# Modulation panels computed in the input projection, and a cache ring that is allocated early and filled ahead

**Profiler page.** How to read it: one execution, slowest core, us unless ns; L and a number is a source line. 1 busy time by engine, 2 the same in 40 slices (tenths; PEclk the granted TensorE clock), 3 DMA queues, 4 the chain that set the end, 5 groups by cost and what they waited for, 6 DMA issues and landing times. The chain is left out here.

```text
span 2292.2 us, 54953 instructions
## 1 busy us (share of the span) xinstructions
PE 1980.9 (86%) x24267; PEld 1370.0 (60%) x24267; DVE 587.9 (26%) x1474; ACT 402.2 (18%) x1101; POOL 71.6 (3%) x130
## 2 busy tenths in 40 slices
PE   6979577777689999989897786899999999999975
PEld 4755355555557777656566774666776676666633
DVE  2023244444520000123155533311112111111103
ACT  2004233333310000011132310211111111011102
POOL 0000010110000000000000000000010000000001
PEclk9998788998989999989998668999999999999987
DMA  8329699999582323085521030998999898879894
GB/s 266 128 75 387 191 342 279 340 329 277 207 293 74 110 74 128 0 282 183 155 74 33 13 90 7 344 394 328 372 383 373 334 367 329 326 275 382 332 408 168
DMA packets 265433, 541.59 MB, mean 236 GB/s; under 512 B 27509, under 2 KB 74674, under 8 KB 265196
## 3 DMA queue, kind: packets, MB, share of 16 engines
q1 hardware_dynamic: 250374, 490.26, 60.5%
q0 software_dynamic: 13088, 45.49, 5.8%
q10 hardware_dynamic: 1734, 2.32, 0.4%
HBM read 523.28 MB, written 14.75 MB: 235 GB/s over the span
## 5 line engine op out<-in xcount | busy, mean ns | idle before, releaser
L2461 PE MATMUL PS<-moe_ring,moe_X 128*32 128x256 f32 (+1 forms) x5760 | 310.2, 366 | 24.4 <-DMA moe_ring<-in_moe_w 18.1
L2461 PEld LDWEIGHTS PS<-moe_ring,moe_X 128*32 128x32 f32 x5760 | 192.2, 111 | 126.6 <-issue 19.1
L2481 PE MATMUL PS<-moe_ring,moe_HT 128*32 128x256 f32 x4224 | 258.0, 380 | 2.0 <-DVE moe_Y L2734 1.7
L1034 PE MATMUL PS<-H,ffn_ring 128*128 128x320 f32 x704 | 191.7, 436 | 3.5 <-ACT H L238 3.5
L2461 PE MATMUL PS<-moe_ring,H 128*32 128x256 f32 (+1 forms) x3456 | 184.8, 365 | 4.6 <-issue 4.6
L2481 PEld LDWEIGHTS PS<-moe_ring,moe_HT 128*32 128x32 f32 x4224 | 142.8, 111 | 66.0 <-issue 5.7
L1034 PEld LDWEIGHTS PS<-H,ffn_ring 128*128 128x128 f32 x704 | 135.0, 192 | 60.0 <-issue 4.9
L2616 ACT ACTIVATE moe_silu<-PS 128x128 f32<-128x128 f32 (+1 forms) x144 | 38.7, 269 | 659.0 <-PE PS L2461 659.0
L2461 PEld LDWEIGHTS PS<-moe_ring,H 128*32 128x32 f32 x3456 | 116.2, 111 | 63.7 <-issue 7.6
L413 PE MATMUL PS<-H,w_ring 128*128 128x320 f32 x512 | 144.9, 446 | 10.8 <-DMA w_ring<-in_w_in_even 5.6
L741 PE MATMUL PS<-ident,KV 128*128 128x128 f32 x832 | 119.5, 301 | 36.6 <-DMA KV<-in_cache_win_kv 22.7
(11 more groups left out here) (486 smaller groups left out, 2005.7 us busy)
## 6 DMA issues: line engine op xcount, KB each, us to landing
moe_ring<-in_moe_w SPq DMA_DIRECT2D x168, 1024.0 KB, 9.9
moe_ring<-in_moe_w SPq DMA_DIRECT2D x40, 2048.0 KB, 15.9
ada_ring<-in_ada_w SPq DMA_DIRECT2D x24, 2048.0 KB, 14.5
KV<-in_cache_win_kv SPq DMA_DIRECT2D x80, 512.0 KB, 16.2
KV<-in_cache_moba_kv SPq DMA_DIRECT2D x64, 512.0 KB, 14.4
KV<-in_cache_moba_kv POOLq DMA_DIRECT2D x64, 512.0 KB, 10.2
ffn_ring<-in_ffn_w SPq DMA_DIRECT2D x14, 2048.0 KB, 12.0
moe_ring<-in_moe_w SPq DMA_DIRECT2D x32, 512.0 KB, 7.6
```

What stands on the lines that cost most here:

```text
L1034: mm = pe.matmul(PS[:, 2 * (f % 2) + w, 0:TOK], RING[:, (n + w) % R, k, m * P:(m + 1) * P], rhs[:, k, :], start=(k == 0), stop=(k == KT - 1))
L2461: mm = pe.matmul(PS[32 * j:32 * j + 32, i % 2, 0:2 * w].rearrange("p (a n) -> p a n", a=2), X[:, k, UNIT * u:UNIT * (u + 1)], RING[:, slot ...
L2481: mm = pe.matmul(PS[32 * g:32 * g + 32, 3, 0:256], HT[:, i % 2, 32 * j:32 * j + 32], rows[:, 256 * g:256 * (g + 1)], start=(j == 0), stop= ...
```

**Starting point.**

| | before |
|---|---|
| time, median of 3 runs | 2298.69 us (2294.56 to 2300.51) |
| the profiled execution's own time | 2293.76 us |
| span of the profile | 2292.2 us |
| TensorE matmuls busy | 1980.9 us (86%) |
| first and last TensorE matmul of the projection | 44.3 to 150.6 us |
| prompt attention | 166.4 to 251.3 us |
| sample attention | 260.3 to 629.6 us |
| DMA, mean over the span | 236 GB/s |

**Task.**

```python
def trunk(x, c, mixers, ffns, norm_g, ada_w, ada_b, final_g):
    for layer in range(DEPTH):
        mod = jnp.dot(jax.nn.silu(c), ada_w[layer]) + ada_b[layer]
        sh1, sc1, g1, sh2, sc2, g2 = jnp.split(mod[:, None, :], 6, axis=-1)
        out, st = mixers[layer % 2](rmsnorm(x, norm_g[layer, 0]) * (1.0 + sc1) + sh1)
        x = x + g1 * out
        x = x + g2 * ffns[layer % 2](rmsnorm(x, norm_g[layer, 1]) * (1.0 + sc2) + sh2)

def even_project(h):
    p = jnp.dot(h, w_in_even)            # 1024 -> 3072 columns: q, k, v of mixers A and B

def even_prompt(h):
    qa, ka, va, qb, kb, vb = even_project(h)
    return even_output(dilated_prompt(qa, ka, va), moba_prompt(qb, kb, vb), h)

def even_sample(h):
    qa, ka, va, qb, kb, vb = even_project(h)
    k_all = jnp.concatenate([cache_win_kv[:, :, 0], ka], axis=1)      # 2048 cached rows per sample
    v_all = jnp.concatenate([cache_win_kv[:, :, 1], va], axis=1)
    return even_output(dilated_sample(qa, k_all, v_all, 2048),
                       moba_sample(qb, kb, vb, cache_moba_kv, page_table), h)
```

**Patch.**

- The twelve modulation panels are taken out of prompt attention and put into the input projection: after every second tile one multiply and the turn of the panel before; their loads stand between the loads of the weight panels. Two scalings that used them move too. PSUM bank 5 holds the products, bank 6 the turned ones, so the tiles have five banks instead of seven; the modulation ring has three slots instead of four.
- The ring of cached rows is allocated before the storing of the new rows, and all its six slots are requested in that phase by GpSimd: the far rows of the first two pairs of samples.
- Sample attention takes its items in another order, with those six first (after the new rows of each pair), and the pairs 0 and 1 in halves.
- TensorE no longer waits for the constants at the start of sample attention, only before the first output; ScalarE takes its exponential between its two copies of turned keys instead of after both.

```diff
-    def project_phase(w, c0, cols, R, rhs, evac, split, ring=None, afterwards=..., norm=None, mean=None):
+    def project_phase(w, c0, cols, R, rhs, evac, split, ring=None, afterwards=..., norm=None, mean=None, ada=None, norms_ahead=()):
...
+                asked = 0
                 for n in range(ring.loaded, len(panels)):
                     if n >= R:
                         sp.wait_ge(tile_done, upto[n - R])
                     ring.load(sp, n)
+                    if ada and n:
+                        for a in range(asked, min(asked + (2 if n > 1 else 1), ada.N)):
+                            ada.load(sp, a)
+                            asked = a + 1
+                if ada:
+                    for a in range(asked, ada.N):
+                        ada.load(sp, a)
...
                     last.then_inc(tile_done, 1)
+                    if ada and g % 2:
+                        ada.multiply(pe, g // 2)
+                        if g > 1:
+                            ada.turn(pe, g // 2 - 1)
...
+        ada = Modulation([(0, n) for n in range(4, AN_)] + [(1, n) for n in range(4)], (5,), ((6, 0),), R=3)
+        project_phase(w, c0, cols, R, H, evac, split, norm=Norm(which, bank), ada=ada, norms_ahead=(1, 2))
...
+    class CacheRing:
+        SLOTS = 6
+        def __init__(self, stack):
+            self.KV = stack.enter_context(nc.sbuf_tensor("KV", [P, self.SLOTS, 2, 2, 2, 512], F32, side="right"))
...
+            far, later = [(0, p) for p in range(1, FAR_TILES // 2 + 1)], [(1, 1), (1, 2), (0, 4), (1, 3), (1, 4), (0, 5), (1, 5), (1, 6), (1, 7), (1, 8)]
...
+            self.items = [(b, m, p) for b in range(2) for m, p in [(0, 0), (1, 0)] + far]
+            self.items += [(b, m, p) for b in range(2) for m, p in later]
+            self.items += [(b, m, p) for b in range(2, NB // 2) for m, p in whole]
...
     def kv_rows_phase(QKV, NAT, cache):
...
+            @block.gpsimd
+            def _(gp):
+                for j in range(cache.SLOTS):
+                    cache.load_window(gp, j, cache.landed_odd)
...
     def prompt_attention_phase(QKV, NAT):
-        ada, LAG = Modulation([(0, n) for n in range(4, AN_)] + [(1, n) for n in range(4)], (6,), ((7, 0),)), 3
...
-                    if 0 <= n - LAG < ada.N:
-                        ada.multiply(pe, n - LAG)
...
-                    if 0 <= n - LAG - 1 < ada.N:
-                        ada.turn(pe, n - LAG - 1)
...
     sample attention, TensorE:
-                pe.wait_ge(consts_in, 80)
     sample attention, ScalarE:
-                    if n < N and n in RING:
-                        copy_keys(act, copy, n, 0, kt_s)
+                    if n in RING:
+                        copy_keys(act, copy, n, 0, 0, kt_s)
                     if 0 <= n - 1 < N:
                         exp(n - 1)
+                    if n in RING:
+                        copy_keys(act, copy, n, 1, 0, kt_s)
+                    if 0 <= n - 1 < N:
                         probabilities(n - 1)
```

More of the change, by code:

```diff
@@ L375, in arrived, with project_phase @@
                 pe.wait_ge(self.panel_in[n % self.R], 16 * (n // self.R + (n % self.R > 0)))
-    def project_phase(w, c0, cols, R, rhs, evac, split, ring=None, afterwards=lambda sp: None, norm=None, mean=None):
+    def project_phase(w, c0, cols, R, rhs, evac, split, ring=None, afterwards=lambda sp: None, norm=None, mean=None, ada=None, norms_ahead=()):
         ring = ring or Panels(w, c0, cols, R)
@@ L384, in project_phase @@
         upto = [sum(1 for t in tiles if t[0] <= n) for n in range(len(panels))]
-        banks = [b for b in range(8) if not (norm and b == norm.bank or mean and b == mean.bank)]
+        taken = [each.bank for each in (norm, mean) if each] + (list(ada.product_banks) + [b for b, _ in ada.places] if ada else [])
+        banks = [b for b in range(8) if b not in taken]
         B = len(banks)
@@ L415, in _ @@
                     last.then_inc(tile_done, 1)
+                    if ada and g % 2:
+                        ada.multiply(pe, g // 2)
+                        if g > 1:
+                            ada.turn(pe, g // 2 - 1)
                     if mean and g >= 2:
                         mean.add(pe, g - 2)
+                if ada:
+                    ada.turn(pe, ada.N - 1)
                 if mean:
@@ L433, in _ @@
                         evac(dve, chain, g, PS[0:width, banks[g % B], 0:TOK], width).then_inc(out_v, 1)
+                    if ada and g % 2 and g > 1:
+                        ada.add(dve, g // 2 - 1)
+                if ada:
+                    ada.add(dve, ada.N - 1)
+                    for which in norms_ahead:
+                        ada.scales(dve, chain, which)
                 if mean:
@@ L444, in _ @@
                         evac(act, None, g, PS[0:width, banks[g % B], 0:TOK], width).then_inc(out_s, 1)
+                        if ada:
+                            ada.copy(act, g // 2)
                     if mean:
@@ L468, in gated_residual, with norm_and_project @@
         return evac
-    def norm_and_project(which, bank, w, c0, cols, R, evac, split, afterwards=lambda sp: None):
-        project_phase(w, c0, cols, R, H, evac, split, None, afterwards, Norm(which, bank))
-    def kv_rows_phase(QKV, NAT):
+    def norm_and_project(which, bank, w, c0, cols, R, evac, split):
+        ada = Modulation([(0, n) for n in range(4, AN_)] + [(1, n) for n in range(4)], (5,), ((6, 0),), R=3)
+        assert 2 * ada.N == cols // P and split
+        project_phase(w, c0, cols, R, H, evac, split, norm=Norm(which, bank), ada=ada, norms_ahead=(1, 2))
@@ new lines, in hybrid_step, with load_window, landed, signals @@
+    class CacheRing:
+        SLOTS = 6
+        def __init__(self, stack):
+            self.KV = stack.enter_context(nc.sbuf_tensor("KV", [P, self.SLOTS, 2, 2, 2, 512], F32, side="right"))
+            self.landed_first = [nc.alloc_semaphore(name=f"kv_in{i}") for i in range(self.SLOTS)]
+            self.landed_odd = [nc.alloc_semaphore(name=f"kv_odd_in{i}") for i in range(self.SLOTS)]
+            self.far = io["cache_win_kv"][:, 0:FAR_TILES * 256].rearrange("b (i m r) a h e -> b i m r (a h e)", m=16, r=16)
+            self.near = io["cache_win_kv"][:, FAR_TILES * 256:PAST].rearrange("b (i p) a h e -> b i p (a h e)", p=P)
+            far, later = [(0, p) for p in range(1, FAR_TILES // 2 + 1)], [(1, 1), (1, 2), (0, 4), (1, 3), (1, 4), (0, 5), (1, 5), (1, 6), (1, 7), (1, 8)]
+            whole = [(0, 0), (1, 0), (0, 1), (1, 1), (1, 2), (0, 2), (1, 3), (0, 3), (1, 4), (0, 4), (1, 5), (0, 5), (1, 6), (1, 7), (1, 8)]
+            assert 2 * len(far) == self.SLOTS and FAR_TILES == 6 and TILES_A == 10 and NPAGE == 16
+            self.items = [(b, m, p) for b in range(2) for m, p in [(0, 0), (1, 0)] + far]
+            self.items += [(b, m, p) for b in range(2) for m, p in later]
+            self.items += [(b, m, p) for b in range(2, NB // 2) for m, p in whole]
+            self.keyed = [n for n, (b, m, p) in enumerate(self.items) if p]
+        def load_window(self, eng, j, landing):
+            b, m, p = self.items[self.keyed[j]]
+            for s in range(2):
+                for x in range(2):
+                    t = 2 * (p - 1) + x
+                    src = self.far[2 * b + s, t, :, 0:8] if t < FAR_TILES else self.near[2 * b + s, t - FAR_TILES]
+                    eng.dma_start(self.KV[:, j % self.SLOTS, s, x].rearrange("p a n -> p (a n)"), src).then_inc(landing[j % self.SLOTS], 16)
+        def landed(self, j, odd):
+            def signals(i):
+                if i < self.SLOTS:
+                    return 64 if odd else 0
+                return 32 if self.items[self.keyed[i]][1] == 1 else 0 if odd else 64
+            return sum(signals(i) for i in range(j % self.SLOTS, j + 1, self.SLOTS))
@@ L477, in kv_rows_phase @@
+    def kv_rows_phase(QKV, NAT, cache):
         R = 4
@@ L535, in _ @@
                 sp.dma_start(BIAS[:], io["prompt_bias"]).then_inc(bias_in, 16)
-                for n in range(ada.N):
-                    ada.load(sp, n)
             @block.tensor
@@ L596, in _ @@
                         dve.tensor_scalar(S[:, s, P:384], S[:, s, P:384], rden[:, s, 1:2], None, ALU.mult).then_inc(normed, 1)
[L597 to L600, removed]
             @block.scalar
@@ L612, in _ @@
                                        accum_out=denom[:, s, 1:2]).then_inc(exped, 1)
-                    if 0 <= n - LAG < ada.N:
-                        ada.copy(act, n - LAG)
                     if 1 <= n <= N:
@@ L626, in _, with sample_attention_phase @@
                         act.activation(H[lo:lo + 64, 4 * m + h // 2, 0:SEQ], PS[lo:lo + 64, 4 + a % 2, 0:SEQ], ACT.Copy).then_inc(stored, 1)
-    def sample_attention_phase(QS, NATS):
-        SLOTS = 6
-        KV = sb("KV", [P, SLOTS, 2, 2, 2, 512])
+    def sample_attention_phase(QS, NATS, cache):
+        SLOTS, KV = cache.SLOTS, cache.KV
+        sems.extend(cache.landed_first + cache.landed_odd)
```

(58 more changed lines are left out.)

**Predicted.** Three phases trade time, with barriers making every term count in full and TensorE bounding the projection. The terms 41 + 8 + 4 - 48 gave 5 us more, about 2304 us, 8 times in 10 between 2280 and 2323 us.

**Outcome.** Run time went up by 1.8%.

The changed kernel takes 2339.82 us (median of 4 runs, 2338.15 to 2341.20), the kernel before 2299.60 us beside it. The ratio is 1.0182, with a 95% interval from 1.0157 to 1.0208: slower by about 1.8%, and outside the predicted range.

What follows compares the result with a forecast made beforehand.

Steps and rivals of the forecast that it cites:

- storing the rows: Phase storing new rows: sharing the DMA with the early requests was to cost 4 us more.
- Projection: Input projection, bound by TensorE: inserted multiplies and turns 34.6 us, first and last panels about 6, together 41 us more.
- Prompt attention: Prompt attention: without the filler, most heads were expected at TensorE's low clock, about 8 us more.
- Sample attention: Sample attention: 42 us from early transfers and 6 us from earlier exponential and filled ring, together 48 us less.
- The way to the slower side: DMA idles until first slot release, all heads at low clock: 35 us saved, 12 lost, 2321 us; slower had chance 0.38.
- the way to the faster side: High clock in prompt attention, heads about 4.7 us, far rows the stream's slow part: some 2280 us; faster had chance 0.36.

**Why the prediction was wrong.**

The main cause of the slower time is one wait. In the changed kernel GpSimd requests 24 transfers of cached rows in the phase that stores the new rows, and at the end of that phase's block GpSimd stays in its DRAIN instruction for 48.4 us, until those transfers have landed. All engines wait for it at the barrier. The phase took 59.8 us instead of 14.5, which is 45.3 of the 47.5 us by which the two profiled spans differ. With the same requests made one phase later, where 93 us of prompt attention cover them, the phase took 15.5 us and the kernel 2292.7 us, level with the 2293.4 us of the kernel before beside it (ratio 1.0008, interval 0.9982 to 1.0034).

The step of the prediction that failed is the sentence that storing the rows would cost 4 us more because it shares the DMA with the early requests. It priced the sharing, which is real but small: the sync engine waited 11.9 us instead of 3.7 for the last store. It had no term for GpSimd's own wait, as if a request whose semaphore is waited for two phases later held up nobody until then. The runs show that this does not hold for GpSimd:

- With the same transfers requested at the same time by ScalarE, GpSimd's DRAIN took 34 ns. The phase ended at 229.7 us, while the transfers were still running at 238 GB/s, and took 33.9 us, most of it ScalarE's own issuing. So neither the traffic nor the stores had held it.
- With GpSimd asking only after the stores had landed (one run), the stores were undisturbed, GpSimd's DRAIN took 47.1 us and the phase 72.9 us: issue and landing of the 24 transfers came on top.
- In all three runs in which GpSimd made these early requests its DRAIN ended less than 2 us behind the end of the last of its packets in the trace: 254.9 behind 253.2 us in the changed kernel, 267.1 behind 265.3 with the request in prompt attention, 269.9 behind 268.1 with the request after the stores.

No wait for these transfers stands in the kernel's own text of that phase. The trace puts it at the DRAIN at the block's end, and not at the clearing of the phase's semaphores behind it, which took 0.05 us in the changed kernel.

The other terms, in the order of the prediction:

- Projection, forecast 41 us more: 44.9. TensorE was the limit. Its busy time in the phase rose by 37.1 us, from 106.25 to 143.31, where 34.6 were reckoned, and the first inserted product waited 6.52 us for its panel, where 6 us were allowed for the start and the end together.
- Prompt attention, forecast 8 us more: 6.9 in the changed kernel, 7.8 in the kernel before with only the twelve modulation panels moved into the projection. The mechanism was right. Without the modulation work as a filler a head takes 5.98 us where it took 5.01, at a granted clock of 0.50 throughout, the lower of the two levels; before, the stretch with the filler ran at 0.96. Moving TensorE's work out of a phase bound by a chain across engines made the phase longer.
- Sample attention, forecast 48 us less: 52.4 against the profile of the kernel before, 45.9 against that of the kernel with only the modulation moved, whose code is the same there as before. The total came out, but the runs do not bear out its two parts, 42 us from moving 12.6 MB early and 6 us from the earlier exponential and the filled ring. The early rows did not save their full DMA time: the DMA engines then stood idle for the first 18 us of the phase (share 0.04). The stream behind that ran at 323 GB/s (375 to 675 us), where the phase had 296 on average before (260 to 630 us). And TensorE's waits for the exponentials fell from 41.6 to 19.6 us, by more than the 6 us allowed. So the closeness of 48 is in part luck. The filled ring, the new order and the earlier exponential were changed together, and what each is worth is not shown.

Leaving out the wait, these terms nearly cancel: 44.9 + 6.9 - 52.4 is -0.6 us. The forecast of practically no change fits the kernel without the wait (2292.7 us), and that is not the kernel that was timed. The way to the slower side that the prediction named, a DMA that idles until the first slot is released with all heads at the low clock, did come in its mechanism, but it is not what made the kernel slower: sample attention still saved 52.4 us where that way reckoned with 35, and prompt attention lost 6.9 where it reckoned with 12. Of the way to the faster side, the slow far rows were seen (236 GB/s alone), the high clock in prompt attention was not; its 2280 us are not worked out in the prediction.

**What to carry to other kernels.**

Before a transfer is requested ahead across a phase border, look at which engine requests it and what that engine does at the border: here GpSimd did not leave the phase until its own transfers had landed, so requests of GpSimd belong into a phase that is longer than the transfers. Work that filled a wait on one engine cost nothing where it was; moved to a phase that this engine bounds, it cost its full length there, and the clock of the phase it left fell from 0.96 to 0.50. An idle stretch that a trace puts down to an engine long finished calls for a look at what else ends with it: at landings, and at each engine's DRAIN on the line that is waited at.

**What the hardware showed that was not expected.**

- GpSimd's DRAIN at the end of a block took 34 ns when GpSimd had no transfers of its own under way, and 43.9 to 48.4 us when 24 transfers of 512 KB were.
- GpSimd issued the 24 transfers in 12.52 us, each in 0.54 to 0.76 us. ScalarE needed 32.79 us for the same 24 at the same time: its first twelve issues took 0.61 to 0.74 us each, the twelve behind them 1.10 to 2.39. At 236 GB/s one transfer takes about 2.2 us, so this looks like an issue held back by the running transfers; it was not tried apart.
- The DMA engines were equally busy (share 1.03 to 1.05) at 236 GB/s with the far rows alone and at 408 GB/s in a stretch of sample attention. A full share does not say which rate is reached. The same far rows moved at 250 to 260 GB/s when they were requested in prompt attention. What makes them slow was not tried.
